# Halo products of a two-layer encoder kernel on quarters of TensorE's columns

### What does this kernel compute?

```python
h = x                                     # (4, 8192, 1024)
# layer 0
z = rmsnorm(h, g0) @ even_w_in[0]         # 1536 columns: u, v (gMLP) and zb (pooling)
ya = mixer_a(...)                         # spatial gating in blocks of 128 positions
yb = mixer_b(...)                         # trailing means of 2, 4, 8, 16 positions
h = h + concat([ya, yb]) @ even_w_out[0]  # the output projection, 1024 x 1024
h = h + (silu(hn @ wg) * (hn @ wu)) @ wd  # hn = rmsnorm(h); wd is the down projection, 2816 x 1024
# layer 1: its causal convolutions (width 31 and 3) look back over 30 positions,
# so each core needs layer 0's result for the 32 positions ahead of its own
z = rmsnorm(h, g2) @ odd_w_in[0]
...
return rmsnorm(h, final_g)
```

### What was edited?

The halo's products in the output projection and in both halves of layer 0's down projection no longer all write PSUM partitions 0 to 31. Step k writes partitions 32q to 32q+31 with q = k mod 4, which puts its stationary operand on the q-th 32 columns of the array. A bank then holds four partial sums, and VectorE adds them to the residual rows one after another, each waiting for the one before. In the first down half the halo's steps of a weight unit come after the other blocks' steps instead of between them. The wait for the halo's input rows now stands behind the wait for PSUM, which changes nothing in what is awaited.

```diff
@@ -451,12 +451,17 @@
                              start=k == 0, stop=k == KC - 1)
             i.then_inc(*S.ps.up(group))
 
-        def rows(group, pos, view, lhs, np_=128):
+        def rows(group, pos, view, lhs):
             p = take(group)
             w.wait_ge(*loaded(pos))
             for k in range(KC):
-                i = e.matmul(p[0:np_, :], lhs(k), view[:, k, :], start=k == 0, stop=k == KC - 1)
+                i = e.matmul(p[:], lhs(k), view[:, k, :], start=k == 0, stop=k == KC - 1)
             i.then_inc(*S.ps.up(group))
+
+        def halo_mm(p, lhs, rhs, k, n):
+
+            q = slice(k % 4 * 32, k % 4 * 32 + 32)
+            return e.matmul(p[q, :], lhs, rhs, start=k < 4, stop=k >= n - 4)
 
         def even_rows(t, b):
             if b == H:
@@ -535,7 +540,14 @@
 
         def out_block(kind, t, b, mix, c, two):
             for half, (pos, (view,)) in enumerate(two):
-                rows((kind, t, b, half), pos, view, lambda k: mix[:, k, c], 32 if b == H else 128)
+                if b == H:
+                    p = take((kind, t, b, half))
+                    w.wait_ge(*loaded(pos))
+                    for k in range(KC):
+                        i = halo_mm(p, mix[:, k, c], view[:, k, :], k, KC)
+                    i.then_inc(*S.ps.up((kind, t, b, half)))
+                else:
+                    rows((kind, t, b, half), pos, view, lambda k: mix[:, k, c])
 
         def out_even(t, two):
             for b in blocks_of(t):
@@ -595,15 +607,20 @@
                 for k in range(k0, k1):
                     w.wait_ge(*made(lead, t, k))
                     for b, p in zip(blocks, ps):
-                        i = e.matmul(p[0:32 if b == H else 128, :], act_cols(lead, t, k, b), view[:, k - k0, :],
-                                     start=k == 0, stop=k == FC - 1)
+                        if b == H:
+                            continue
+                        i = e.matmul(p[:], act_cols(lead, t, k, b), view[:, k - k0, :], start=k == 0, stop=k == FC - 1)
                         if k == FC - 1:
                             i.then_inc(*S.ps.up(("dn", lead, t, half, b)))
+                for k in range(k0, k1) if blocks[0] == H else ():
+                    i = halo_mm(ps[0], act_cols(lead, t, k, H), view[:, k - k0, :], k, FC)
+                    if k == FC - 1:
+                        i.then_inc(*S.ps.up(("dn", lead, t, half, H)))
                 if part < 2:
                     i.then_inc(*S.wread.up(pos))
                     release(S.wread, pos)
                 else:
-                    release(S.ps, ("dn", lead, t, half, NB - 1))
+                    release(S.ps, ("dn", lead, t, half, blocks[0] if blocks[0] == H else NB - 1))
                 yield part
             held.difference_update(mine)
 
@@ -615,8 +632,10 @@
                     w.wait_ge(*loaded(pos))
                     for k in range(k0, k1):
                         w.wait_ge(*made(lead, t, k))
-                        i = e.matmul(p[0:32 if b == H else 128, :], act_cols(lead, t, k, b), view[:, k - k0, :],
-                                     start=k == 0, stop=k == FC - 1)
+                        if b == H:
+                            i = halo_mm(p, act_cols(lead, t, k, b), view[:, k - k0, :], k, FC)
+                        else:
+                            i = e.matmul(p[:], act_cols(lead, t, k, b), view[:, k - k0, :], start=k == 0, stop=k == FC - 1)
                 i.then_inc(*S.ps.up(("dn", lead, t, half, b)))
                 yield b
             release(S.ps, ("dn", lead, t, half, NB - 1), 3)
@@ -1090,12 +1109,17 @@
                             in1=ugate(t)[:, :, ecols(t, b)], op=ALU.mult).then_inc(*S.gated.up((t, b)))
 
         def resid(group, t, b, half):
-            hap, np_ = h_of(t, b), 32 if b == H else 128
-            if b == H and group[0] == "o0":
+            rows = h_of(t, b)[:, half * 512:(half + 1) * 512]
+            w.wait_ge(S.ps, group)
+            if b == H:
                 w.wait_ge(S.x[9], H)
-            w.wait_ge(S.ps, group)
-            e.tensor_tensor(out=hap[:, half * 512:(half + 1) * 512], in0=bank(group)[0:np_, :],
-                            in1=hap[:, half * 512:(half + 1) * 512], op=ALU.add).then_inc(*S.resid.up(group))
+                for q in range(4):
+                    if q > 0:
+                        w.wait_ge(S.resid, (group, q - 1))
+                    e.tensor_tensor(out=rows, in0=bank(group)[q * 32:(q + 1) * 32, :], in1=rows,
+                                    op=ALU.add).then_inc(*S.resid.up((group, q) if q < 3 else group))
+            else:
+                e.tensor_tensor(out=rows, in0=bank(group)[:], in1=rows, op=ALU.add).then_inc(*S.resid.up(group))
             empties(group, S.resid, group)
 
         def down_resid(lead, t, half):
```

### Where does the old version spend its time?

How to read it: one execution, slowest core, us unless ns; L and a number is a source line. 1 busy time by engine, 2 the same in 40 slices (tenths; PEclk the granted TensorE clock), 3 DMA queues, 4 the chain that set the end, 5 groups by cost and what they waited for, 6 DMA issues and landing times.

```text
span 2671.4 us, 38134 instructions; the slowest of 8 cores (2657.3 to 2671.4 us)
## 1 busy us (share of the span) xinstructions
PE 2592.1 (97%) x13058; PEld 1235.6 (46%) x13058; DVE 1576.4 (59%) x2362; ACT 701.6 (26%) x1211; POOL 336.0 (13%) x549
## 2 busy tenths in 40 slices
PE   6999998999999999999999999999999999999998
PEld 3584643444444444444444444444444444444443
DVE  5422796753568554784637836488265855479722
ACT  4521213222232321322223222222223222131221
POOL 3101003101011010100101010101102001010100
PEclk9999999999999999999999999999999999999999
DMA  9797996996479764853647545465556646463342
GB/s 215 148 206 158 218 234 169 195 221 198 170 191 219 220 215 164 231 189 134 218 156 218 195 137 214 156 218 180 178 187 186 217 146 202 159 204 140 136 178 106
DMA packets 151724, 496.04 MB, mean 186 GB/s; under 512 B 85200, under 2 KB 85712, under 8 KB 108400
## 3 DMA queue, kind: packets, MB, share of 16 engines
q1 hardware_dynamic: 136704, 406.64, 45.1%
q0 software_dynamic: 14832, 86.96, 18.1%
HBM read 482.98 MB, written 63.96 MB: 205 GB/s over the span
## 4 chain that ended last, share of the span: by engine, by line
PE 91%; DMA 5%; DVE 1%; issue 1%; ACT 1%; POOL 1%; SPq 0%; DVEq 0%; POOLq 0%; ACTq 0%
PE ps L450 55%; PE ps L598 20%; PE ps L458 12%; DMA kept<-sb_wr 3%; DMA sb_wr<-w_units 2%; PE ps L618 2%; PE ps L442 1%; DMA sb_h<-x 0%; DVE sb_h L1097 0%; POOL sb_rsd L1373 0%; DVE sb_hnt L1040 0%; PE ps L518 0%; PE ps L497 0%; PE ps L481 0%; ACT sb_hnt L779 0%
## 5 line engine op out<-in xcount | busy, mean ns | idle before, releaser
L450 PE MATMUL ps<-sb_hA,sb_wr 128*128 128x512 bf16 (+1 forms) x4160 | 834.5, 362 | 2.3 <-DMA sb_hA<-sb_hnt 1.5
L450 PE MATMUL ps<-sb_hB,sb_wr 128*128 128x512 bf16 (+1 forms) x3200 | 693.7, 379 | 12.1 <-DMA sb_wr<-w_units 8.3
L1148 DVE SCALAR_TENSOR_TENSOR sb_acc<-sb_hc,sb_cw,sb_acc 128x512 f32<-128x512 bf16 x960 | 669.7, 748 | 0.0
L450 PEld LDWEIGHTS ps<-sb_hA,sb_wr 128*128 128x128 bf16 x4160 | 406.3, 98 | 421.8 <-issue 4.8
L598 PE MATMUL ps<-sb_wr,sb_actT 128*128 128x512 bf16 (+1 forms) x2634 | 582.0, 380 | 4.2 <-DVE sb_h L1097 3.4
L450 PEld LDWEIGHTS ps<-sb_hB,sb_wr 128*128 128x128 bf16 x3200 | 312.0, 98 | 386.2 <-issue 20.7
L1097 DVE TENSOR_TENSOR sb_h<-ps,sb_h 128x512 f32<-128x512 f32 (+1 forms) x260 | 166.7, 684 | 493.6 <-PE ps L598 382.1
L1111 DVE TENSOR_TENSOR sb_actT<-ps,sb_Fall 128x512 bf16<-128x512 f32 (+2 forms) x376 | 245.8, 654 | 347.2 <-PE ps L450 333.3
L866 ACT ACTIVATE sb_Fall<-ps 128x512 f32<-128x512 f32 (+2 forms) x376 | 214.1, 571 | 891.4 <-PE ps L450 669.5
L598 PEld LDWEIGHTS ps<-sb_wr,sb_actT 128*128 128x128 bf16 (+1 forms) x2634 | 255.3, 98 | 322.3 <-issue 24.8
L779 ACT ACTIVATE sb_hnt<-sb_h 128x1024 bf16<-128x1024 f32 x161 | 168.9, 1051 | 343.8 <-DVE sb_h L1097 336.1
(11 more groups left out here) (114 smaller groups left out, 1137.3 us busy)
## 6 DMA issues: line engine op xcount, KB each, us to landing
sb_wr<-kept SPq DMA_DIRECT2D x240, 1024.0 KB, 6.5
sb_wr<-w_units POOLq DMA_DIRECT2D x53, 1024.0 KB, 15.8
sb_wr<-kept SPq DMA_DIRECT2D x52, 896.0 KB, 5.4
kept<-sb_wr SPq DMA_DIRECT2D x36, 1024.0 KB, 15.2
sb_g<-grow SPq DMA_DIRECT2D x38, 512.0 KB, 9.7
sb_h<-x SPq DMA_DIRECT2D x33, 512.0 KB, 11.5
out<-sb_h POOLq DMA_DIRECT2D x28, 512.0 KB, 3.8
sb_wr<-w_units POOLq DMA_DIRECT2D x10, 896.0 KB, 11.3
```

Of the source, the lines that this page charges most:

```text
L450: i = e.matmul(p[:, 0:n], view[:, k, oc * 128:(oc + 1) * 128], src[:, k, seg[0]:seg[1]], start=k == 0, stop=k == KC - 1)
L1148: e.scalar_tensor_tensor(out=acc[:, c, :], in0=src, scalar=col, in1=acc[:, c, :], op0=ALU.mult, op1=ALU.add).then_inc(*S.tap.up((t, c, j)))
```

### How long did it take before?

| | |
|---|---|
| median of 3 runs | 2672.44 us (2671.03 to 2672.99) |
| profiled execution, its own time | 2672.98 us |
| profiled span of the slowest core | 2671.4 us (the cores: 2657.3 to 2671.4) |
| TensorE busy | 2592.1 us (97%) |
| VectorE busy | 1576.4 us (59%) |
| ScalarE, GpSimd busy | 701.6, 336.0 us |
| chain that ended last | PE 91%, DMA 5%, DVE 1% |
| DMA share, 200 to 240 us | 1.01 and 1.02 in two windows of 20 us |
| DMA share, 240 to 280 us | 0.52 and 0.67 in two windows of 20 us |
| TensorE granted clock, 80 to 100 us | 0.91 (1.00 in the windows from 100 to 400 us) |

### What happened to the run time?

Change in run time: -0.39%.

| | before | after |
|---|---|---|
| median time | 2674.28 us | 2664.53 us |
| number of executions | 20 | 20 |
| profiled span, slowest core | 2671.4 us | 2663.8 us |
| TensorE busy | 2592.1 us | 2565.4 us |
| VectorE busy | 1576.4 us | 1584.9 us |

The ratio of the times is 0.9961, with a 95% interval of 0.9950 to 0.9973. That lies on the side that was forecast, and the median is inside the range of 2662.5 to 2672.5 us. In some executions of every kernel groups of cores ran at a lower TensorE clock; the medians hold all 20, the ratio leaves these out. So beside the time of the slowest core this text uses the length of single stages, core by core, and the mean span of all cores whose mean granted clock was at least 0.992 ("undisturbed cores").

A forecast was written before the change was run, and what follows sets the result against it. TensorE was taken to set the pace (2592.1 of 2671.4 us busy). 44 freed slots, 9.5 us, less about 1.3 us and perhaps 0.3 us of waits, net about 7.9 us; forecast 2665.5 us, between 2662.5 and 2672.5 us.

The forecast's parts named there:

- the overlap on quarters: Halo products in both projections: four on different quarters share one stream; net about 7.9 us at full overlap, 6.5 if threefold.
- the prediction's count: Down projection: each half's 22 halo products become about 6 slots, freeing 16 + 16 slots at 0.215 us.
- The price of a halo product in the first down half: First down half: halo products cost as much as full ones, 110 products in 28.4 us, 0.215 us each.
- The output projection was forecast to net 1.3 us: Halo's transpose after the output projection: TensorE, 2.6 us early, wants it at 97.0 us; about 1.3 us given back.
- The saving of 12 slots: Output projection: 16 halo products become 4 slots, freeing 12 at 0.215 us each.
- the adds right (6 us): Output projection: eight dependent VectorE adds of 0.68 us take some 6 us, from about 88.3 to 94.5 us.
- the scale too: Halo's norm after the output projection: it scales at 97 us and ends at 98.3 us.
- the one about the clock: First eight halo products, output projection: about 0.43 us each; slow clock passes to what follows, so slots are worth 0.215 us.
- The wait in the down projection: Down projection: five adds at 235.3 us become eight; perhaps 0.3 us lost at the transpose after it.
- The gain survived: After the down projection: loads, glu and convolution shift with TensorE; its 7.7 us wait for GpSimd may swallow part.

### Why was the prediction right, and which terms were off?

**The cause of the gain.** The kernel became 0.39% faster (ratio 0.9961, 0.9950 to 0.9973; medians 2674.28 and 2664.53 us), and the stages that were measured put all of it in the down projection. From the first down product to the next tile's first up product TensorE took 55.82 us before and 46.48 us after, 9.33 us less. Kernels that have only part of the change split this into three terms:

- 4.1 us come from the order of the products. With the halo's products put behind the full ones in each weight unit, but all on the same 32 columns and with a single add, that stretch fell to 51.71 us.
- 6.9 us come from the overlap on quarters. With four quarters but still a single add per bank the stretch was 44.82 us, 6.89 us less than the 51.71. That is what the prediction's count gives, 32 slots of 0.215 us fewer.
- 1.7 us are given back at the halo's transpose, where TensorE waits for VectorE's adds in a row: with all four adds the stretch is 46.48 us and not 44.82.

4.1 + 6.9 - 1.7 = 9.3 us.

**Overlap was the right mechanism.** The prediction said that four products on different quarters share one stream and priced a slot at 0.215 us. The trace of the kernel after shows 8 such products in 0.55 us, counted to the start of the full product behind them. The 22 products of the second down half took 1.41 us on four quarters, counted in the same way, and 4.84 us on one: 3.4 times as fast. The Trainium skill, TensorE: Matmul & The Clock Gate, "Measured speedup vs the span model", gives 2.38 times for three column tiles of 32 columns; this case's trace agrees that they overlap, with 3.4 times for four.

**The price of a halo product in the first down half was read wrong.** The prediction divided 28.4 us by 110 products and wrote 0.215 us. The quotient is 0.258. The 88 full products among them cost 0.215 each, 18.9 us, which leaves 9.5 us for 22 halo products, or 0.43 us each: twice a full product. The surplus of some 0.21 us per step is the price of going to the 32-column form and back; the change of PSUM bank isn't it, since the four full products of a step change their bank each time too and cost 0.215 us. With the quarters used but the halo's product left between the full ones it stays: 1.28 us per step of one halo and four full products, and a stretch of 52.94 us instead of 46.48. With the halo's products put together on one quarter it goes: 4.11 us for the 19 pairs of changes fewer. So the diff's reordering of the loop, which the prediction didn't price at all, was worth 4.1 us, nearly half of the net gain. The Trainium skill, TensorEngine Tiling (Array Packing), "Key Properties", says that changing the tiling mode drains TensorE, unlike changing only the tile. The traces agree, with 0.21 us per pair of changes; the kernel with quarters and the old order shows that the quarters can't avoid it.

**The output projection was forecast to net 1.3 us and netted nothing.** From the last pool map (the products just ahead of the output projection) to the first up product it took 39.21 us before and 39.38 us after (medians of eight cores). The saving of 12 slots, 2.6 us, is real: with three of four adds left out the stretch was 36.5 us. But the eight dependent adds took 6.14 us, and TensorE then waited 2.5 to 2.75 us for the halo's transpose on six of eight cores (1.2 and 1.5 us on the other two). The prediction had the adds right (6 us) and the scale too: it let it start 9.7 us after the first halo product, and on the slowest core it started 9.8 us after it. It was TensorE that came earlier. The step that failed is the one about the clock: the prediction worked from one core, on which the clock was slow through the first halo products, and took it that this slow clock would pass to the products behind them. On four of the eight cores after there was no slow stretch ahead of the transpose at all (mean granted clock 1.00 from 84 to 97 us, against 0.74 to 0.87 on six cores before); those four waited 2.74 us. The one at 0.74 waited 1.20 us, close to the 1.3 that was forecast.

It also left out the clock behind the new wait. On the six cores with the long wait the granted clock from 97 to 107 us was 0.83, which is 1.7 us lost; on the two with the short one it was 1.00, as on all cores before and on all with one add. So like must be compared with like. On cores without a slow stretch ahead of the transpose the stage took 37.53 us before, 39.3 to 39.4 after, and 34.95 with one add: 34.95 + 2.74 + 1.7 = 39.4. There the change cost 1.8 us. On cores with most of it (0.74) the stage took 40.2 to 40.5 us with the old output projection and 39.0 us with the new one: there the change gained 1.2 us, about what was forecast. Over the cores of all kernels that have the one form (20 cores) or the other (16) the mean is 39.2 us for both. With the output projection's part undone the mean span of the cores with a granted clock of at least 0.992 was 2655.7 us, against 2655.8 for the whole change (± 0.8): on average that part is worth nothing, and which way it goes on a core depends on where its slow stretch falls.

**The wait in the down projection was also larger than forecast,** 1.6 us and not 0.3. The halo's bank of the first half comes last now, so VectorE does four halo adds, four full ones and four halo adds again, from 230.95 to 239.5 us without a pause, and the scale comes at 241.9. The prediction counted eight adds in that row, the trace shows twelve.

**The gain survived, as the prediction said.** The next stretch, up to the first LayerNorm sum with its wait for GpSimd, took 148.32 us before and 148.13 after. That wait was 5.5 to 8.6 us over the cores before and 5.4 to 8.7 after: it swallowed nothing.

**Why the total came out close.** The forecast was 7.9 us net. The errors partly cancelled, and that is luck: 4.1 us of order not counted, against 1.4 us of wait too little in the down projection and 1.4 us too much hoped for in the output projection. 7.9 + 4.1 - 1.4 - 1.4 = 9.2 us, near the stage sum of 9.33 - 0.17 and the 9.5 us by which the mean span of the cores at 0.992 or more fell (2665.3 to 2655.8, in different jobs). Luck helped once more in the absolute time. The forecast of 2665.5 us lay 6.9 us under the 2672.44 us that the kernel before had shown in three runs; the drop was 9.75 us, but from 2674.28 us, so the median of 2664.53 us came out only 1.0 us from the forecast.

### What carries over to other kernels?

When matmuls of two widths alternate, divide the stretch by form before pricing a product: the narrow one between wide ones cost twice a wide one here, and merely putting the narrow ones together got 4.1 us back for no extra work. Narrow products on different column quarters do share a stream (3.4 times as fast), but each bank then needs a chain of adds, so count that chain as latency to the next thing TensorE asks for, and see whether that request can stand later (no kernel here tried it). A wait that a saving creates may cost more than its length: here waits of 2.1 us and more were followed by 1.7 us lost to the clock. And where the clock differs from core to core, don't take a wait from one core alone.

### What did the runs show of the hardware?

- A 32-column product between 128-column ones cost 0.42 to 0.43 us, against 0.215 us for a full one and 0.22 to 0.23 us for the same product in a row of its kind. This holds on one quarter and on changing quarters.
- Products on four quarters: 22 in 1.41 us, where one quarter takes 4.84 us.
- Idle times of TensorE at the halo's transpose of 2.11 to 2.75 us (nine cores of two kernels) were followed by a granted clock of 0.83 over the window from 97 to 107 us (a stretch at 1.2 GHz, worth 1.7 us); idle times of 1.11 to 1.61 us in the same place (seven cores) were not. The length alone doesn't decide: behind the wait of 2.66 to 2.68 us for the pooling the clock stayed at 1.00 on two of eight cores before and on four of eight after. What does decide stays open; no kernel was run to vary it.
